# Start addresses of SBUF tiles in a two-network fp32 kernel

### What is the reference?

```python
D_MODEL, SEQ, DEPTH, D_FF = 1024, 256, 2, 2816

def _swiglu(h, w_gu, w_down):
    gate, up = jnp.split(h @ w_gu, 2, axis=-1)
    return (jax.nn.silu(gate) * up) @ w_down

def first_block(x, mem, positions, ...):
    for layer in range(DEPTH):
        x = x + 0.5 * _swiglu(_rmsnorm(x, ffn_pre_norm[layer]), ...)
        h = _rmsnorm(x, mix_norm[layer])
        x = x + (_even_mixer(h, ...) if layer % 2 == 0 else _mla_mixer(h, ...))
        x = x + _memory_cross_attention(_rmsnorm(x, xmem_norm[layer]), _rmsnorm(mem, xmem_mem_norm[layer]), ...)
        x = x + 0.5 * _swiglu(_rmsnorm(x, ffn_post_norm[layer]), ...)
    return x

def second_block(x, p, positions, ...):
    h = x
    for i in range(DEPTH):
        h = layer_norm(DN_ALPHA * h + 0.5 * swiglu(h, ...), ...)
        mix = ...            # i = 0: short convolution and S5 recurrence; i = 1: sparse attention
        h = layer_norm(DN_ALPHA * h + mix, ...)
        h = layer_norm(DN_ALPHA * h + 0.5 * swiglu(h, ...), ...)
        h = h + (p[i] @ ple_w_proj[i]) * jax.nn.sigmoid(h @ ple_w_gate[i])
    return h
```

### What does the change do?

`sb` now follows every tile whose bytes per partition are not a multiple of 128 with a gap tile that fills it up. The constants and the small tiles that live as long as the kernel (C, st, part, root, bn, mv and the two trig tiles) become views of one tile of 1760 words, which is allocated first, ahead of X. The twelve small tiles of the S5 stage become views of one tile of 192 words. The scratch for dynamic DMAs is set to 1024 bytes. No instruction's operation, shape or order is edited.

```diff
--- before.py
+++ after.py
@@ -1,3 +1,4 @@
+import math
 from contextlib import ExitStack
 
 import numpy as np
@@ -19,6 +20,8 @@
 SPLIT = 4
 AHEAD = 3
 RING = 3
+ALIGN = 128
+FIRST = 1760
 NEG = -1.0e30
 GONE = -3.0e38
 ALPHA = 4.0 ** 0.25
@@ -268,7 +271,11 @@
     with ctx:
 
         def sb(name, shape, dt=F32, where=None):
-            return (where or ctx).enter_context(nc.sbuf_tensor(name, shape, dt))
+
+            tile = (where or ctx).enter_context(nc.sbuf_tensor(name, shape, dt))
+            if short := -4 * math.prod(shape[1:]) % ALIGN:
+                (where or ctx).enter_context(nc.sbuf_tensor(name + "_gap", [128, short // 4], F32))
+            return tile
 
         signals = {}
 
@@ -288,6 +295,17 @@
 
 
 
+        cat, cn = consts()[1], consts()[0].shape[1]
+        small_tiles = [("C", [cn]), ("st", [64]), ("part", [2, 2]), ("root", [2]), ("bn", [2, 2, 6]), ("mv", [2, 2]),
+                       ("trig_sn", [2, 40]), ("trig_cs", [2, 40])]
+        together = sb("together", [128, FIRST])
+        views, o = {}, 0
+        for name, s in small_tiles:
+            v = together[:, o:o + math.prod(s)]
+            o += math.prod(s)
+            views[name] = v if len(s) == 1 else v.rearrange("p (a b) -> p a b", a=s[0]) if len(s) == 2 else v.rearrange(
+                "p (a b c) -> p a b c", a=s[0], b=s[1])
+        C, st, part, root, bn, mv, trig_sn, trig_cs = (views[name] for name, _ in small_tiles)
         X = sb("X", [128, 2, D])
         XN = sb("XN", [128, 2, D])
         XH = sb("XH", [128, 8, 256], F32R)
@@ -296,16 +314,7 @@
         whi = [sb(f"whi{i}", [128, UNIT], F32R) for i in range(SPLIT)]
         wlo = [sb(f"wlo{i}", [128, UNIT], F32R) for i in range(SPLIT)]
         gain_sb = [sb(f"gain{i}", [128, D]) for i in range(RING)]
-        cat, cn = consts()[1], consts()[0].shape[1]
-        C = sb("C", [128, cn])
-        st = sb("st", [128, 64])
-        part = sb("part", [128, 2, 2])
-        root = sb("root", [128, 2])
         junk = sb("junk", [128, 2, 512])
-        bn = sb("bn", [128, 2, 2, 6])
-        mv = sb("mv", [128, 2, 2])
-        trig_sn = sb("trig_sn", [128, 2, 40])
-        trig_cs = sb("trig_cs", [128, 2, 40])
         banks = Banks([ctx.enter_context(nc.psum_tensor(f"bank{i}", [128, 512], F32)) for i in range(8)])
         sat, _ = small_at()
         row_of, row_in = {}, {}
@@ -396,7 +405,8 @@
                     s5P = sb("s5_p", [128, 48], F32, s)
                     s5T = sb("s5_T", [128, 2, 16, 256], F32, s)
                     names = ["dt", "mag", "th", "tm", "sn", "cs", "abr", "abi", "den", "fre", "fim", "t1"]
-                    s5v = {n: sb("s5_" + n, [128, 16], F32, s)[:, :] for n in names}
+                    s5all = sb("s5_v", [128, 192], F32, s)
+                    s5v = {n: s5all[:, 16 * i:16 * i + 16] for i, n in enumerate(names)}
                     s5tmp = sb("s5_tt", [128, 8, 128], F32, s)
                     abS1 = sb("ab_s1", [128, 20], F32, s)
                     abS2 = sb("ab_s2", [128, 2048], F32, s)
@@ -3011,7 +3021,7 @@
     arrays = {n: np.ascontiguousarray(a) for n, a in arrays.items()}
     known = None
     for _ in range(2):
-        nc = bacc.Bacc("TRN2", target_bir_lowering=False, num_devices=1)
+        nc = bacc.Bacc("TRN2", target_bir_lowering=False, num_devices=1, dynamic_dma_scratch_size=1024)
         d = {n: nc.dram_tensor("in_" + n, a.shape, mybir.dt.from_np(a.dtype), kind="ExternalInput").ap()
              for n, a in arrays.items()}
         out = nc.dram_tensor("out", (256, D), F32, kind="ExternalOutput").ap()
```

### What does the profiler show before the change?

How to read it: one execution, slowest core, us unless ns; L and a number is a source line. 1 busy time by engine, 2 the same in 40 slices (tenths; PEclk the granted TensorE clock), 3 DMA queues, 4 the chain that set the end, 5 groups by cost and what they waited for, 6 DMA issues and landing times.

```text
span 2400.0 us, 26432 instructions
## 1 busy us (share of the span) xinstructions
PE 2275.3 (95%) x10458; PEld 1838.0 (77%) x10458; DVE 1459.4 (61%) x1900; ACT 1154.4 (48%) x1667; POOL 351.9 (15%) x294
## 2 busy tenths in 40 slices
PE   8999988999999989889999999978999999989998
PEld 6887777788788777777887887547887788777886
DVE  6655655555565567555555776876555555576555
ACT  6544555444455457555444443234444444454443
POOL 0002001100100120101003952721001100211001
PEclk9999999999999999999999999989999999999999
DMA  7656433455565552335656665215655666425553
GB/s 262 196 183 208 137 122 118 157 185 184 179 213 181 166 181 84 119 120 178 189 181 196 188 184 172 82 50 184 186 185 163 189 185 187 153 88 185 184 184 122
DMA packets 111148, 396.59 MB, mean 165 GB/s; under 512 B 13232, under 2 KB 14000, under 8 KB 110896
## 3 DMA queue, kind: packets, MB, share of 16 engines
q1 hardware_dynamic: 111024, 394.90, 52.0%
HBM read 393.80 MB, written 1.05 MB: 165 GB/s over the span
## 4 chain that ended last, share of the span: by engine, by line
PE 81%; DVE 11%; POOL 4%; ACT 3%; issue 1%; DMA 1%; SPq 0%; POOLq 0%; DVEq 0%; ACTq 0%
PE bank L548 25%; PE bank L550 24%; PE bank L549 24%; POOL wlo L2559 3%; PE bank L607 2%; DVE wlo L1697 2%; PE bank L596 1%; ACT whi L1116 1%; DVE X L1850 1%; DVE X L1853 1%; PE bank L665 1%; PE bank L651 1%; PE bank L889 0%; PE bank L640 0%; DMA raw<-in_w_x_kv 0%
## 5 line engine op out<-in xcount | busy, mean ns | idle before, releaser
L1697 DVE TENSOR_TENSOR wlo<-raw,whi 128x1024 fp32r<-128x1024 f32 (+2 forms) x659 | 824.2, 1254 | 529.4 <-ACT whi L1116 522.4
L1116 ACT ACTIVATE whi<-raw 128x1024 fp32r<-128x1024 f32 (+2 forms) x718 | 754.7, 1054 | 562.6 <-PE bank L550 556.6
L548 PE MATMUL bank<-whi,XH 128*128 128x512 f32 (+2 forms) x1840 | 733.9, 399 | 22.3 <-DVE root L1794 8.5
L550 PE MATMUL bank<-whi,XL 128*128 128x512 f32 (+2 forms) x1840 | 717.9, 390 | 0.0
L549 PE MATMUL bank<-wlo,XH 128*128 128x512 f32 (+2 forms) x1840 | 717.1, 390 | 0.0
L548 PEld LDWEIGHTS bank<-whi,XH 128*128 128x128 f32 x1840 | 349.7, 190 | 105.6 <-issue 17.4
L2559 POOL TENSOR_TENSOR wlo<-raw,whi 128x1024 fp32r<-128x1024 f32 x59 | 150.6, 2580 | 1845.8 <-ACT whi L1116 1845.8
L550 PEld LDWEIGHTS bank<-whi,XL 128*128 128x128 f32 x1840 | 348.9, 190 | 72.9
L549 PEld LDWEIGHTS bank<-wlo,XH 128*128 128x128 f32 x1840 | 350.0, 190 | 65.9
L548 PE MATMUL bank<-whi,HH 128*128 128x512 f32 x704 | 279.4, 397 | 0.0
L549 PE MATMUL bank<-wlo,HH 128*128 128x512 f32 x704 | 277.6, 394 | 0.0
(11 more groups left out here) (410 smaller groups left out, 2197.4 us busy)
## 6 DMA issues: line engine op xcount, KB each, us to landing
raw<-in_w_w SPq DMA_DIRECT2D x264, 512.0 KB, 3.6
raw<-in_w_gu_pre SPq DMA_DIRECT2D x88, 512.0 KB, 3.8
raw<-in_w_gu_post SPq DMA_DIRECT2D x88, 512.0 KB, 3.6
raw<-in_w_dn_pre SPq DMA_DIRECT2D x44, 512.0 KB, 3.5
raw<-in_w_dn_post SPq DMA_DIRECT2D x44, 512.0 KB, 3.5
raw<-in_w_x_kv SPq DMA_DIRECT2D x32, 512.0 KB, 3.6
raw<-in_w_sbg_in SPq DMA_DIRECT2D x20, 512.0 KB, 3.7
raw<-in_w_x_q SPq DMA_DIRECT2D x16, 512.0 KB, 3.7
```

Of the source, the lines that this page charges most:

```text
L548: pe.e.matmul(o, xh, hi[:, k, :], start=kt == 0, stop=False)
L550: m = pe.e.matmul(o, xl, hi[:, k, :], start=False, stop=kt == kts - 1)
L1116: act.e.activation(whi[v % SPLIT][:, 0:n], raw[v % RAW][:, 0:n], ACT.Copy).then_inc(*hi_ok.did(v))
L1697: dve.e.tensor_tensor(wlo[v % SPLIT][:, 0:n], raw[v % RAW][:, 0:n], whi[v % SPLIT][:, 0:n].bitcast(F32), ALU.subtract).then_inc(*lo_ok.did(v))
```

### What were the times without the change?

| | |
|---|---|
| time, median of 3 runs | 2406.17 us (2405.87 to 2406.98) |
| profiled execution, its own time | 2401.76 us |
| span of the profiled execution | 2400.0 us |
| TensorE matmul (PE), busy | 2275.3 us, 95% |
| weight loads (PEld), busy | 1838.0 us, 77% |
| VectorE (DVE), busy | 1459.4 us, 61% |
| ScalarE (ACT), busy | 1154.4 us, 48% |
| GpSimd (POOL), busy | 351.9 us, 15% |
| weights and other data from HBM | 393.80 MB, 165 GB/s over the span |
| granted TensorE clock, mean | 0.984 of full speed |

### What was predicted before the run?

The prediction took TensorE to bound the kernel and summed 14.1 us for HH/HL, 2.6 for MH/ML and 3.8 for attention and gate outputs to a gain of 14 to 20, taking 19: 2387 us, range 2364 to 2397.

### Faster or slower?

Change in run time: -0.24%.

The changed kernel takes 2398.07 us (median of 8 runs, 2396.49 to 2401.41) against 2404.71 us for the kernel before (8 runs, 2402.86 to 2406.98): a ratio of 0.9976, with a 95% interval of 0.9967 to 0.9986. It is 6.6 us faster; the forecast was 19.

The account below looks back on a forecast made before the run.

Parts of the forecast that it names:

- TensorE's step is what counts, and addresses set it.: TensorE, busy 95% of the span: the step between 128x512 matmuls counts, 0.227 us for XH/XL, 0.233 for HH/HL, set by address.
- MH, HH and every later stationary tile begin off a boundary: Small tiles ahead of them add 10,408 bytes, 40 past a multiple of 128, so these stationary tiles start off one.
- all 704 HH groups step at 233 ns: HH/HL matmuls in 704 groups of three, each group to save 20 ns, 14.1 us in all.
- The change puts them on one.: The change was to start MH, HH and all later stationary tiles at a multiple of 128 bytes.
- A multiple of 128 is the boundary.: A stationary tile starting at a multiple of 128 bytes was to give the shorter step, as XH's 0.227 us.
- The terms: HH/HL 14.1 us, MH/ML 2.6, attention and gate outputs an estimated 3.8, not all on the path; VectorE and ScalarE nothing.
- XH, which was to stay or, with the 2048-byte start, to gain: XH, already on a 128-byte boundary, was to stay at 0.227 us; a gain from the 2048-byte start explained the low end.
- The range: Forecast time of the changed kernel: 2364 to 2397 us around 2387; faster 0.87, same 0.09, slower 0.04.

### Why was the prediction wrong in its size?

The main cause of the gain: in the eight feed-forward stages, whose stationary tiles are HH and HL, a 128x512 matmul starts every 227 ns (226.8 to 227.1) where the stationary activation tile and the moving weight tile begin at the same place modulo 256 bytes, and every 232.4 to 233.4 ns where they don't. The change brings six of these stages from the second kind to the first and one from the first to the second. What shows it is a crossing in one kernel: with the gaps mended and the weight tiles alone shifted by 128 bytes, the fifth HH stage went from 232.4 to 227.0 ns a step, XH from 227.9 to 233.0, and the time to 2431.2 us against 2394.7. Why 256 bytes is the measure, no run here shows.

- **TensorE's step is what counts, and addresses set it.** Right. The stages are TensorE's, hardly any wait was added (its idle time before the MH group went from 4.2 to 5.4 us), and the evicting engines' share of the chain stays near 10% (VectorE) and 3% (ScalarE). With 64 bytes put in front of the stage tiles of the changed kernel and nothing else, the time rose from 2398.1 to 2408.8 us, above that of the kernel before.
- **"MH, HH and every later stationary tile begin off a boundary", and all 704 HH groups step at 233 ns.** This step failed. It was read from one stretch, and the lengths were summed as if tiles lay end to end. They are rounded up to 32 bytes; the fifth HH stage began at 1408 past a multiple of 2048, with the weight tiles at 128, and already stepped at 226.9 ns.
- **"The change puts them on one."** This step failed too: the gap ignores that rounding, and the first HH stage ended 64 bytes off (233.4 ns, no gain), the fifth 32 off (226.9 to 233.4, 1.7 us lost). With the gap counted from the rounded length the kernel took 2394.7 us, ratio 0.9956 to the kernel before.
- **A multiple of 128 is the boundary.** Wrong. It is the agreement with the moving tile: at a multiple of 128, but 128 away from the weight tile modulo 256, the fifth stage stood at 232.4 to 233.3 ns in two kernels. The starts at multiples of 2048 give nothing of their own: with gaps alone, and the first tiles 128 bytes past one as before, the kernel took 2394.4 us.
- **The terms.** From the mean steps of both traces times the number of matmuls, HH gave (232.49 - 228.56) x 2112 = 8.3 us where 14.1 stood in the sum; MH (233.12 - 228.80) x 384 = 1.7 where 2.6 stood; the attention and gate outputs and the small gate product, summed in the same way, 2.7 less the 0.4 that ev_oh lost, where 3.8 stood. XH, which was to stay or, with the 2048-byte start, to gain, lost (227.88 - 227.63) x 5520 = 1.4: after a break its stream takes longer to settle, in each kernel where XH and the weight tiles begin at multiples of 2048 (a median of nine steps) against those where they begin 128 bytes past one (six). Together 10.9 us.
- **The clock was not in the sum.** Of the 10.9 us, 6.6 arrived. The two profiled executions differ in it: the mean granted clock is 0.984 before and 0.978 after. The windows of the changed kernel at 300 to 360 and 1020 to 1080 us (window and its length; busy us of PE, PEld, DVE, ACT, POOL; clock; DMA share; GB/s) show two places:

```profile
300.00:360.00 60.00, 53.50 (x254) 43.24 (x252) 33.73 (x48) 33.22 (x50) 0.00 (x0) 0.91 0.36 112
1020.00:1080.00 60.00, 52.59 (x244) 42.63 (x243) 34.01 (x64) 32.15 (x66) 0.00 (x0) 0.94 0.33 106
```

The same windows of the kernel before:

```profile
300.00:360.00 60.00, 52.16 (x258) 42.07 (x257) 35.26 (x50) 35.38 (x54) 0.00 (x0) 0.97 0.39 122
1020.00:1080.00 60.00, 52.36 (x255) 42.45 (x254) 34.80 (x66) 33.26 (x67) 0.00 (x0) 1.00 0.35 120
```

  There matmuls run at 1.2 GHz, the lower of the clock's two levels. Their steps in the changed kernel's timeline are 344.60 - 344.17 = 0.43 us, right behind a wait of TensorE for VectorE of 2.0 us. The kernel before has the same wait there and steps at 344.39 - 344.16 = 0.23 behind it (the last two lines):

```profile
344.17 0.63 PE L560 MATMUL bank<-whi,ev_ol 128*128 128x512 f32 x1
344.60 0.63 PE L558 MATMUL bank<-whi,ev_oh 128*128 128x512 f32 x1
...
344.16 0.39 PE L550 MATMUL bank<-whi,ev_ol 128*128 128x512 f32 x1
344.39 0.40 PE L548 MATMUL bank<-whi,ev_oh 128*128 128x512 f32 x1
```

  Over repeated runs the median clock is 0.979 after and 0.982 before, and in one kernel, that with all tiles equal modulo 256, runs at 0.984 and 0.978 lie 10.3 us apart. A difference of 0.003 is then an estimated 5 us; over all 80 runs with a clock on record, compared within their kernels, the fit is 1.5 us for each 0.001, an estimated 4.4. Either is about the 4.3 us that are missing. At an equal clock of 0.981 the one run of the changed kernel took 2396.5 us and ten runs of the kernel before 2405.3 on average, 8.8 us apart. Why the changed kernel's runs were granted less stays open: the kernel with the gap mended, which differs in 32 and 64 bytes at two stages, ran at 0.979 to 0.983. So the part of the clock is likely, and not shown by an experiment.
- **The range.** 2364 to 2397 missed 2398.07 by 1 us: the first stage left slow, the fifth lost and the clock left out were each enough for that.

### What carries over to other kernels?

For streams of fp32r matmuls with a new weight load for each, try giving the stationary and the moving tile the same start modulo 256 bytes; here that is worth 6 ns in 233. Look at the addresses that the build hands out, since an allocator's rounding defeats gaps computed from the lengths alone. Before a step is multiplied by a count, read it in every stage that the count covers.

### What did the runs show of the hardware?

- The weight load itself takes 188 ns in fast and slow stages alike; only the distance to the next start changes. The Trainium skill ("TensorE: Matmul & The Clock Gate", section "Back-to-back issue gap") says that in a stream of weight loads and matmuls the spacing is set by both, and the traces agree: moving either tile alone changes it. The same section of the Trainium skill has, at full clock, about 216 ns for a matmul of 512 columns by itself and 131 measured in a stream; no feed-forward stage here averages under 226.8, and the measurement decides.
- A fast stream repeats steps of 227, 227 and 226 ns; a slow one repeats, for one, 231, 238 and 231, or, at a difference of 128, a cycle of seven or eight steps between 228 and 241 (the fifth stage with the gap counted from the rounded length) or 229 and 237 or 238 by turns (the same stage with gaps alone). After a break XH needs a median of six steps before and nine after until it settles at 227.
- All starts here are multiples of 32 bytes, and yet they differ by 6 ns. The Trainium skill ("SBUF — State Buffer", section "Specifications (TRN2)") tells of lines of 16 bytes in SBUF; that alone would make no difference between these starts, while the runs measured 226.9 and 233.3 ns.
